# Cache pages fetched by 32 indirect DMAs from row numbers made on the chip, in place of 192 page copies with a register load each

## The chip, the cores and the metric

The kernel runs on one core of a Trainium2 chip. The metric is the device time of one execution in microseconds (us), from the first to the last instruction of the program and the little around it. The engines are TensorE (PE), VectorE (DVE), ScalarE (ACT), GpSimd (POOL) and SyncE (SP); each runs its own list of instructions in order, and they wait for each other through semaphores.

## The reference

One layer of a decoder, run for a prompt of 256 tokens and for 8 sampled requests of 8 tokens each, which share all weights. In the attention of the sampled requests, the past (1024 tokens for each request) lies in 8 pages of 128 tokens, and a page table says where each logical page is stored:

```python
kidx_past = cache_kidx[page_table].reshape(b, past, IDX_DIM)
kidx_all = jnp.concatenate([kidx_past, ki], axis=1)
# _dsa_attend: scores of all keys by the indexer, then the 256 best, then attention over these
score = jnp.einsum('bths,bth->bts', jax.nn.relu(s), wi) * (N_IDX_HEADS ** -0.5)
_, idx = lax.top_k(score, topk)
rows = _take(page_table, pi // PAGE_SIZE) * PAGE_SIZE + pi % PAGE_SIZE
k_sel = jnp.where(in_past, k_pool[rows], _take(k, ni))
v_sel = jnp.where(in_past, v_pool[rows], _take(v, ni))
logits = jnp.einsum('btkgd,btskd->btkgs', qg, k_sel) * (HEAD_DIM ** -0.5)
out = jnp.einsum('btkgs,btskd->btkgd', jax.nn.softmax(logits), v_sel)
```

Around it stand a norm, one input projection, a recurrent branch, the merge of the two branches, an output projection, a mixture of 32 experts and a per-layer embedding. All is in float32.

## The kernel before

All 320 tokens (256 prompt, 64 sampled) go through the core together. A weight matrix is split into a high part (ACT, `high`, line 1581) and a low part (DVE, line 1838, or POOL, line 1211), and TensorE multiplies in three passes (line 1335: 48 matmuls of 320 columns for one block of 128 output channels, a "unit"; a unit is issued as two halves of 24). The weights come over SP's queue into a ring of two slots. Projections that aren't split (`brr`, `bra`) are line 1322, 16 matmuls to a unit.

The order of the work from the recurrent branch to the merge is written out by `schedule`: the steps of the attention are listed, and units of the projections are put between them with `fill_in`. All engines follow that one list, each in its own way. The steps of the sampled requests are:

- `si_t`, `si_s`, `si_w` (lines 1408, 1420, 1428): index keys of two requests at a time are transposed, multiplied and weighted, for four pairs p = 0 to 3. ACT copies the transposed keys (lines 1695 and 1696), DVE doubles them (line 1965). The buffer `kx_raw` holds two pairs, so the keys of pair p >= 2 may be fetched when pair p - 2 has been transposed (`si_tmm`).
- `sc`, `tk`, `sel`: the scores go to SBUF (line 1970), and 32 rounds of DVE's max instruction find the threshold of the 256 best.
- for each of the 8 requests b: `sa_t` (line 1483) transposes the keys of one half, ACT copies them into `KT` (line 1736), `sa_l` (lines 1497 and 1500) makes the logits of all 1088 keys with the selection added as a bias, DVE takes the maximum (line 2025), ACT the exponential (line 1746), DVE scales by the sum (lines 2030 and 2031), `sa_p` (line 1511) transposes the probabilities, ACT copies them, `sa_v` (lines 1522 and 1525) multiplies by the values.

TensorE's list for one request is: one half unit, `sa_l(b)`, `sa_t(2b+2)`, two half units, `sa_p(b)`, one half unit, `sa_v(b)`, `sa_t(2b+3)`. A "round" below is this piece, counted from one `sa_t` behind `sa_v` to the next; the half units in it are sometimes units of `brr`. `k_r` holds the keys of one request in two halves and `v_r` the values of one request. So a half of the keys of request b + 1 may be fetched when that half of b has been transposed (`sa_tmm`), and the values of b when `sa_v(b-1)` is done (`sa_vmm`).

The pages are fetched by POOL. For each page it loads the page's number from the table in DRAM into a register and issues one copy of the page, 128 tokens onto 128 partitions:

```python
def page(b, g):
    return pool.value_load(A["page_table"][b:b + 1, g:g + 1], min_val=0, max_val=A["cache_k"].shape[1] - 1)
...
for g in range(4 * hf, 4 * hf + 4):
    r = page(b, g)
    pool.dma_start(k_r[:, g, :],
                   A["cache_k"][0, bass.ds(r, 1)].rearrange("a p h d -> (a p) (h d)")
                   ).then_inc(k_in[hf], 16)
```

That is 64 copies each of index keys (line 1193, 32 KB), keys (line 1221) and values (line 1232, 128 KB both). In the loop over the requests POOL's list is keys(b+1, first half), values(b), keys(b+1, second half). Between the index keys and that loop, POOL also makes the low part of some weight tiles (line 1211, `low`), and the pages of request 0 are fetched between them.

## Time and profile before

| | |
|---|---|
| median of 3 runs | 2076.3 us (2074.49 to 2110.14) |
| the profiled execution: its time, its span | 2102.68 us, 2101.0 us |
| mean granted clock of TensorE in it | 0.914 |
| busy: PE, PEld, DVE, ACT, POOL | 89%, 75%, 55%, 41%, 9% |
| read from HBM, written | 353.15 MB, 10.72 MB |

### The profile page before, as it was taken

Reading aid. Unit: us, or ns where it says so; the run is one execution under the profiler, and the core shown is the slowest. Engines: PE = TensorE matmul, PEld = TensorE weight load, DVE = VectorE, ACT = ScalarE, POOL = GpSimd, SP = SyncE. Lnnn points to the kernel's source line nnn. Section 1 sums busy time; section 2 is a strip of 40 time slices with the busy share of each in tenths; the row PEclk is TensorE's granted clock in tenths of the full one; section 3 lists DMA queues with packets and bytes.
Section 4 is the critical chain, followed back from the end, with each engine's and each line's share of the span. In section 5 each row is a group of like instructions: output and inputs, shape, how many; then the busy total and the mean of one; then the engine's idle time right before and its main releaser. Section 6 shows DMA issues by size and latency. Waiting matters only on the chain.

```text
span 2101.0 us, 26096 instructions
## 1 busy us (share of the span) xinstructions
PE 1874.3 (89%) x9628; PEld 1571.7 (75%) x9628; DVE 1145.3 (55%) x1375; ACT 870.7 (41%) x987; POOL 190.5 (9%) x235
## 2 busy tenths in 40 slices
PE   5998659748998887899999889999999999997898
PEld 3998448646886666698699768868877886885798
DVE  4875235888842111132343338865883885886532
ACT  4332245454432212232132317735762773774432
POOL 1110113341321212100000000000000000000000
PEclk9999879878999877799999769988997999999999
DMA  7554213323345353356465419975992995997440
GB/s 209 134 136 114 71 50 101 81 78 95 110 135 141 90 140 95 93 150 247 124 174 136 141 40 344 367 250 186 366 364 72 365 370 196 326 366 208 141 125 26
DMA packets 389873, 365.41 MB, mean 174 GB/s; under 512 B 20804, under 2 KB 363892, under 8 KB 388664
## 3 DMA queue, kind: packets, MB, share of 16 engines
q1 hardware_dynamic: 381560, 345.03, 52.7%
q0 software_dynamic: 8192, 18.89, 3.1%
q8 instruction: 62, 1.02, 0.2%
q14 instruction: 59, 0.48, 0.1%
HBM read 353.15 MB, written 10.72 MB: 173 GB/s over the span
## 4 chain that ended last, share of the span: by engine, by line
PE 69%; DVE 10%; POOLq 9%; issue 9%; ACT 2%; DMA 1%; DVEq 0%; POOL 0%; SPq 0%; ACTq 0%
PE psum L1335 18%; PE psum L626 17%; POOLq L1183 8%; PE psum L643 8%; PE psum L699 5%; PE psum L1322 5%; PE psum L609 5%; PE psum L661 2%; PE psum L1263 2%; PE psum L575 1%; PE psum L692 1%; DVE arena L1980 1%; DVE arena L1978 1%; PE psum L1307 1%; ACT weights_high L1581 1%
## 5 line engine op out<-in xcount | busy, mean ns | idle before, releaser
L830 DVE TENSOR_TENSOR weights_low<-arena,weights_high 128x2048 fp32r<-128x2048 f32 x192 | 439.5, 2292 | 81.0 <-ACT weights_high L725 81.0
L1335 PE MATMUL psum<-input_high,weights_high 128*128 128x320 f32 x1264 | 412.5, 326 | 46.0 <-ACT arena L1644 26.4
L725 ACT ACTIVATE weights_high<-arena 128x2048 fp32r<-128x2048 f32 x192 | 367.3, 1916 | 90.8 <-PE psum L626 55.2
L1335 PE MATMUL psum<-input_low,weights_high 128*128 128x320 f32 x1264 | 401.4, 318 | 0.0
L1335 PE MATMUL psum<-input_high,weights_low 128*128 128x320 f32 x1264 | 401.0, 317 | 0.0
L1335 PEld LDWEIGHTS psum<-input_high,weights_high 128*128 128x128 f32 x1264 | 247.4, 196 | 62.8 <-ACT arena L1644 31.7
L1335 PEld LDWEIGHTS psum<-input_low,weights_high 128*128 128x128 f32 x1264 | 247.4, 196 | 1.1
L1335 PEld LDWEIGHTS psum<-input_high,weights_low 128*128 128x128 f32 x1264 | 246.4, 195 | 0.1
L1838 DVE TENSOR_TENSOR weights_low<-arena,weights_high 128x1024 fp32r<-128x1024 f32 x128 | 150.8, 1221 | 107.9 <-ACT weights_high L1581 107.9
L626 PE MATMUL psum<-weights_high,gathered_high 128*128 128x512 f32 x512 | 204.1, 399 | 0.0
L1581 ACT ACTIVATE weights_high<-arena 128x1024 fp32r<-128x1024 f32 x162 | 161.8, 1050 | 94.7 <-PE psum L1335 64.3
L626 PE MATMUL psum<-weights_high,gathered_low 128*128 128x512 f32 x512 | 201.0, 393 | 0.0
L626 PE MATMUL psum<-weights_low,gathered_high 128*128 128x512 f32 x512 | 201.0, 393 | 0.0
L1322 PE MATMUL psum<-arena 128*128 128x320 f32 x512 | 140.6, 434 | 0.0
L1322 PEld LDWEIGHTS psum<-arena 128*128 128x128 f32 x512 | 97.0, 191 | 39.7 <-issue 1.1
L626 PEld LDWEIGHTS psum<-weights_high,gathered_low 128*128 128x128 f32 x512 | 97.1, 190 | 20.6
L626 PEld LDWEIGHTS psum<-weights_high,gathered_high 128*128 128x128 f32 x512 | 97.3, 190 | 20.1 <-issue 0.7
L626 PEld LDWEIGHTS psum<-weights_low,gathered_high 128*128 128x128 f32 x512 | 97.4, 190 | 19.5
L643 PE MATMUL psum<-weights_high,hidden_high 128*128 128x512 f32 x256 | 100.0, 391 | 7.3 <-DVE hidden_low L956 7.3
L609 PE MATMUL psum<-arena 128*128 128x128 f32 (+1 forms) x384 | 105.0, 425 | 0.0
L643 PE MATMUL psum<-weights_high,hidden_low 128*128 128x512 f32 x256 | 99.6, 389 | 0.0
L643 PE MATMUL psum<-weights_low,hidden_high 128*128 128x512 f32 x256 | 99.6, 389 | 0.0
(310 smaller groups left out, 2492.0 us busy)
## 6 DMA issues: line engine op xcount, KB each, us to landing
arena<-in_w SPq DMA_DIRECT2D x384, 512.0 KB, 7.5
arena<-in_w_in SPq DMA_DIRECT2D x64, 1024.0 KB, 5.7
arena<-in_w_out SPq DMA_DIRECT2D x16, 1024.0 KB, 5.9
arena<-in_w_ple_gate SPq DMA_DIRECT2D x16, 1024.0 KB, 6.5
arena<-in_cache_k POOLq DMA_DIRECT2D x64, 128.0 KB, 2.3
arena<-in_w_br_rnn SPq DMA_DIRECT2D x8, 1024.0 KB, 5.8
arena<-in_cache_v POOLq DMA_DIRECT2D x64, 128.0 KB, 2.3
arena<-in_w_br_attn SPq DMA_DIRECT2D x8, 1024.0 KB, 5.4
```

Of the source, the lines that this page charges most:

```text
L609: last = mm(bank(q)[:, P * a:P * (a + 1)], htok[0:n, tt, P * k:P * (k + 1)], S[0:n, tt, :], start=(tt == 0), stop=(tt == 2))
L626: last = mm(bank(e % 2), x[:, c:c + P], y[:, 512 * k:512 * (k + 1)], start=(q == 0 and k == 0 and n == 0), stop=(q == 3 and k == 3 and n = ...
L643: last = mm(bank(4 + n), x[:, P * k:P * (k + 1)], y[:, 512 * n:512 * (n + 1)], start=(e == 0 and k == 0 and a == 0), stop=(e == EPG - 1 an ...
L661: mm(bank(2 + d % 2, T), outst[:, P * d:P * (d + 1)], ST[:], start=True, stop=True).then_inc(s["sc_mm"], 1)
L699: last = mm(bank(j % 2, T), x[:, P * k:P * (k + 1)], y[:], start=(k == 0 and n == 0), stop=(k == KD - 1 and n == 2))
L725: nc.scalar.activation(stage[m % STG][0][:], mslots[m % MRING], ACT.Identity).then_inc(s["high"], 1)
L830: v.tensor_tensor(lo[:], mslots[m % MRING], hi[:].bitcast(F32), ALU.subtract).then_inc(s["split"], 1)
L1183: return pool.value_load(A["page_table"][b:b + 1, g:g + 1], min_val=0, max_val=A["cache_k"].shape[1] - 1)
L1322: last = mm(acc[:, 0:T], w[:, k, :], (rnnT if kind == "brr" else qT)[:, k, :], start=(k == 0), stop=(k == 7))
L1335: last = mm(acc[0:m, 0:T], x[:, P * k:P * k + m], y[:], start=(k == 0 and n == 0), stop=(k == KD - 1 and n == 2))
L1581: nc.scalar.activation(stage[t % 2][0][:, c], slots[n % RING][:, c], ACT.Identity).then_inc(tile_high, 1)
L1838: v.tensor_tensor(lo[:, c], raw[:, c], hi[:, c].bitcast(F32), ALU.subtract).then_inc(tile_split, 1)
```

## The change

A cache is read as rows of several consecutive tokens: 16 rows of 8 tokens to a page for index keys and values, 32 rows of 4 tokens for keys. The table of pages is copied once to all 128 partitions. DVE makes, for each request and each partition d, the row number 16 * page[d // 16] + d % 16 (and twice that, plus 0 or 1, for the two halves of the keys). One indirect DMA then fetches for each partition its row: 8 for the index keys (256 KB each), 16 for the keys (512 KB), 8 for the values (1 MB).

Partition d now holds tokens 8d to 8d + 7 of a request, where before it held token d of each page. So block g of 128 keys is every eighth token, and three places turn the order back or follow it: the scores are written with a step of 8 elements (`sc`), the keys are written into `KT` with a step of 8 (ACT in `sa_t`), and `sa_p` transposes every eighth column of the probabilities.

```diff
@@ -25,6 +25,8 @@
 PAST = 1024
 PAGE = 128
 NPG = PAST // PAGE
+ROWS = P // NPG
+RUN = PAGE // ROWS
 HD = 64
 NH = 16
 NKV = 4
@@ -104,9 +106,11 @@
         for r in range(P):
             rep[b * TS + r % TS, b, r] = 1.0
     iota = np.tile(np.arange(1, P + 1, dtype=np.float32), (P, 1))
+    row_of = (d[:, None] // ROWS == np.arange(NPG)[None, :]) * float(ROWS)
+    row_in = (d % ROWS).astype(np.float32)[:, None]
     parts = [("cos", cos), ("sin", sin), ("rot", rot), ("bones", bones), ("ones", ones), ("ident", ident),
              ("utri", utri), ("tri", tri), ("trib", trib), ("e8", e8), ("mpair", mpair.reshape(P, -1)),
-             ("nk", nk), ("nkb", nkb), ("rep", rep.reshape(P, -1)), ("iota", iota)]
+             ("nk", nk), ("nkb", nkb), ("rep", rep.reshape(P, -1)), ("iota", iota), ("row_of", row_of), ("row_in", row_in)]
     at, n = {}, 0
     for name, a in parts:
         at[name] = (n, a.shape[1])
...
@@ -387,7 +391,9 @@
         ktbuf = take(2 * KEYS)
         top_x = shared + 6144
         xtok = arena[:, shared:top_x].rearrange("p (t d) -> p t d", t=3)
+        pages = nc.alloc_sbuf_tensor_at("pages", [P, NB * NPG], I32, offset=base + 4 * top[0])
         prob = take(KEYS)
+        page_part = prob[:, NB * NPG:2 * NB * NPG].rearrange("p (b g) -> p b g", b=NB)
         probT = take(9 * P)
         score = take(KEYS)
         x0 = arena[:, top[0]:top[0] + KD * T].rearrange("p (k t) -> p k t", k=KD)
@@ -421,6 +427,8 @@
         spt = take(4 * CR).rearrange("p (a c) -> p a c", a=4)
         small = take(64)
         m8 = take(8)
+        page_rows = nc.alloc_sbuf_tensor_at("page_rows", [P, 3, NB], I32, offset=base + 4 * top[0])
+        take(3 * NB)
 
         vec_raw = probT[:, 0:P]
         st_raw = score[:, 0:DR]
...
@@ -1080,6 +1089,8 @@
             for tt in range(2):
                 sp.dma_start(xtok[:, tt, :], A["x_prompt"][0, P * tt:P * (tt + 1), :]).then_inc(x_in, 16)
             sp.dma_start(xtok[0:NS, 2, :], A["x_sample"].rearrange("b t d -> (b t) d")).then_inc(x_in, 16)
+            sp.dma_start(pages[:], A["page_table"].rearrange("(o b) g -> o (b g)", o=1).broadcast_to((P, NB * NPG))
+                         ).then_inc(pages_in, 16)
             rows = [("ln1", V_LN1, 16), ("ln2", V_LN2, 16), ("ln3", V_LN3, 16), ("conv_b", V_CB, 8), ("b_a", V_BA, 8),
                     ("b_x", V_BX, 8), ("lam", V_LAM, 8)]
             for name, at, n in rows:
@@ -1179,20 +1190,25 @@
             nc.gpsimd.memset(wx[:], 0.0).then_inc(zeroed, 1)
             nc.gpsimd.memset(xpad[:], 0.0).then_inc(zeroed, 1)
 
-            def page(b, g):
-                return pool.value_load(A["page_table"][b:b + 1, g:g + 1], min_val=0, max_val=A["cache_k"].shape[1] - 1)
-
+            kidx_rows = A["cache_kidx"][0].rearrange("a (r t) d -> (a r) (t d)", t=RUN)
+            key_rows = A["cache_k"][0].rearrange("a (r t) h d -> (a r) (t h d)", t=RUN // 2)
+            value_rows = A["cache_v"][0].rearrange("a (r t) h d -> (a r) (t h d)", t=RUN)
+
+            def gather(dst, src, which, b):
+
+
+                return pool.indirect_dma_start(
+                    dst, None, src, bass.IndirectOffsetOnAxis(ap=page_rows[:, which, b:b + 1], axis=0))
+
+            pool.wait_ge(rows_ready, 1)
             for p in range(4):
                 if p == 0:
                     pool.wait_ge(xt_cp, KD)
                 if p >= 2:
                     pool.wait_ge(si_tmm, 2 * p - 2)
                 for b2 in range(2):
-                    for g in range(NPG):
-                        r = page(2 * p + b2, g)
-                        pool.dma_start(kx_raw[:, p % 2, b2, g, :],
-                                       A["cache_kidx"][0, bass.ds(r, 1)].rearrange("a p d -> (a p) d")
-                                       ).then_inc(kx_in[p % 2], 16)
+                    gather(kx_raw[:, p % 2, b2].rearrange("p g d -> p (g d)"), kidx_rows, 0, 2 * p + b2
+                           ).then_inc(kx_in[p % 2], 16)
                 if p == 1:
                     pool.wait_ge(spill_out, 16)
                     pool.wait_ge(h_ready, KD)
@@ -1216,21 +1232,15 @@
                     pool.wait_ge(si_tmm, 8)
                 else:
                     pool.wait_ge(sa_tmm, 4 * (b - 1) + 2 * hf + 2)
-                for g in range(4 * hf, 4 * hf + 4):
-                    r = page(b, g)
-                    pool.dma_start(k_r[:, g, :],
-                                   A["cache_k"][0, bass.ds(r, 1)].rearrange("a p h d -> (a p) (h d)")
-                                   ).then_inc(k_in[hf], 16)
+                gather(k_r[:, 4 * hf:4 * hf + 4, :].rearrange("p g d -> p (g d)"), key_rows, 1 + hf, b
+                       ).then_inc(k_in[hf], 16)
 
             def values(b):
                 if b == 0:
                     pool.wait_ge(pbias_ready, 2)
                 else:
                     pool.wait_ge(sa_vmm, b)
-                for g in range(NPG):
-                    r = page(b, g)
-                    pool.dma_start(v_r[:, g, :], A["cache_v"][0, bass.ds(r, 1)].rearrange("a p h d -> (a p) (h d)")
-                                   ).then_inc(v_in, 16)
+                gather(v_r.rearrange("p g d -> p (g d)"), value_rows, 0, b).then_inc(v_in, 16)
 
             for what, i in pool_steps:
                 if what == "split":
@@ -1397,7 +1407,7 @@
                 if c == 2:
                     return
                 if c == 0:
-                    pe.wait_ge(kx_in[p % 2], 16 * 16 * (p // 2 + 1))
+                    pe.wait_ge(kx_in[p % 2], 16 * 2 * (p // 2 + 1))
                 n = 2 * p + c
                 if n == 0:
                     pe.wait_ge(pi_read, 2)
@@ -1470,7 +1480,7 @@
 
             def sa_t(x):
                 b, hp = divmod(x, 2)
-                pe.wait_ge(k_in[hp], 16 * 4 * (b + 1))
+                pe.wait_ge(k_in[hp], 16 * (b + 1))
                 if x == 0:
                     pe.wait_ge(pa_lg, 8)
                 elif x >= 3:
@@ -1507,14 +1517,14 @@
                     pe.wait_ge(sa_kcp, 4 * b + 6)
                 if b:
                     pe.wait_ge(sa_out, b)
+                past = prob[:, 0:PAST].rearrange("r (p g) -> r g p", g=RUN)
                 for g in range(8):
-                    nc.tensor.transpose(bank(2 + g // 4)[:, P * (g % 4):P * (g % 4 + 1)], prob[:, P * g:P * (g + 1)],
-                                        ident)
+                    nc.tensor.transpose(bank(2 + g // 4)[:, P * (g % 4):P * (g % 4 + 1)], past[:, g, :], ident)
                 nc.tensor.transpose(bank(4)[0:NS, 0:P], prob[:, PAST:KEYS], ident).then_inc(sa_pmm, 1)
 
             def sa_v(b):
                 pe.wait_ge(sa_pT, b + 1)
-                pe.wait_ge(v_in, 16 * NPG * (b + 1))
+                pe.wait_ge(v_in, 16 * (b + 1))
                 for j in range(2):
                     out = bank(4)[:, 64 * j:64 * (j + 1)]
                     for g in range(9):
@@ -1733,7 +1743,8 @@
                         act.wait_ge(sbias_ready, 1)
                     else:
                         act.wait_ge(sa_lmm, b)
-                    nc.scalar.activation(KT[:, j, 512 * hp:512 * (hp + 1)], bank(2 + s % 2),
+                    dst = KT[:, j, 0:PAST].rearrange("d (p g) -> d g p", g=RUN)[:, 4 * hp:4 * hp + 4, :]
+                    nc.scalar.activation(dst, bank(2 + s % 2).rearrange("d (g p) -> d g p", g=4),
                                          ACT.Identity).then_inc(sa_kcp, 1)
 
             def sa_l(b):
@@ -1794,6 +1805,20 @@
             dve.wait_ge(pre_t, 2)
             v.tensor_copy(stT[:], bank(3)[:, 0:256].rearrange("p (c s) -> p c s", c=CR)).then_inc(pre_cp, 2)
 
+            def page_row_numbers():
+
+                dve.wait_ge(pages_in, 16)
+                dve.wait_ge(consts_in, 32)
+                row_of = C("row_of").rearrange("p (b g) -> p b g", b=1).broadcast_to((P, NB, NPG))
+                row = small[:, 40:48]
+                link(v.tensor_tensor(page_part, pages.rearrange("p (b g) -> p b g", b=NB), row_of, ALU.mult))
+                link(v.tensor_reduce(row, page_part, AX_X, ALU.add))
+                link(v.tensor_scalar(row, row, C("row_in"), None, ALU.add))
+                v.tensor_copy(page_rows[:, 0, :], row)
+                for hf in range(2):
+                    last = v.tensor_scalar(page_rows[:, 1 + hf, :], row, 2.0, float(hf), ALU.mult, ALU.add)
+                last.then_inc(rows_ready, 1)
+
             def decay_rate():
 
                 dve.wait_ge(lam_act, 1)
@@ -1851,6 +1876,7 @@
             low(0)
             normalise(0, x0, V_LN1, G, lambda k: input_low(0, k))
             low(1)
+            page_row_numbers()
             decay_rate()
 
             def rope(t):
@@ -1967,7 +1993,8 @@
 
             def sc(_):
                 dve.wait_ge(si_wmm, 12)
-                v.tensor_copy(score[0:NS, 0:PAST], psum[0:NS, 5:7, :].rearrange("p a b -> p (a b)"))
+                v.tensor_copy(score[0:NS, 0:PAST].rearrange("q (p g) -> q g p", g=RUN),
+                              psum[0:NS, 5:7, :].rearrange("q a (g p) -> q (a g) p", p=P))
                 link(v.tensor_tensor(score[0:NS, PAST:KEYS], bank(7)[0:NS, 0:NS], C("nk")[0:NS], ALU.mult))
                 v.tensor_tensor(score[0:NS, PAST:KEYS], score[0:NS, PAST:KEYS], C("nkb")[0:NS],
                                 ALU.add).then_inc(sc_read, 1)
```

POOL's queue, where the first half of the keys of request 3 ends and the values of request 2 begin, is before (`TENSOR_LOAD`, `REGISTER_ALU` and `ISA` are the register load of one page, with the address worked out; `sa_pv` is the semaphore `sa_vmm`):

```order
L1221 DMA arena<-in_cache_k 128x256
L1183 TENSOR_LOAD in_page_table_ptr [waits sa_pv]
L1183 REGISTER_ALU
L1183 TENSOR_LOAD in_page_table
L1183 ISA x2
L1232 ISA
L1232 DMA arena<-in_cache_v 128x256
```

and in the changed kernel, from the weights' low parts to the values of request 3 (`sa_keys_transposed` is `sa_tmm`, `page_rows` the row numbers):

```order
L1227 TENSOR_TENSOR weights_low<-arena,weights_high 128x1024 [waits weights_high]
L1200 DMA arena<-in_cache_k,page_rows 128x1024 [waits sa_keys_transposed] x3
L1200 DMA arena<-in_cache_v,page_rows 128x2048 [waits sa_pv]
L1200 DMA arena<-in_cache_k,page_rows 128x1024 [waits sa_keys_transposed] x2
L1200 DMA arena<-in_cache_v,page_rows 128x2048 [waits sa_pv]
L1200 DMA arena<-in_cache_k,page_rows 128x1024 [waits sa_keys_transposed] x2
L1200 DMA arena<-in_cache_v,page_rows 128x2048 [waits sa_pv]
```

The six rows of a page stood 16 times in a round, and now a round has three rows. The waits stand where they stood, and the order of keys and values on POOL is the same.

On DVE, behind the low part of the second weight tile and ahead of the decay rates, the changed kernel has

```order
L1863 TENSOR_TENSOR weights_low<-arena,weights_high 128x1024 x2
L1814 TENSOR_TENSOR arena<-pages,arena 128x64
L1815 TENSOR_REDUCE arena<-arena 128x8
L1816 TENSOR_SCALAR arena<-arena 128x8
L1817 CAST page_rows<-arena 128x8
L1819 TENSOR_SCALAR page_rows<-arena 128x8 x2
L1826 TENSOR_SCALAR arena<-arena 128x8
```

where the five lines in the middle are new. TensorE's and ACT's instructions are the same in number and order.

## Rows read from the trace of the kernel before

**Rows 1.** The page, the chain of work that ended last, shares by engine.

```profile
PE 69%; DVE 10%; POOLq 9%; issue 9%; ACT 2%; DMA 1%; DVEq 0%; POOL 0%; SPq 0%; ACTq 0%
```

**Rows 2.** The same chain from 657 to 910 us alone, shares by line.

```profile
by line: POOLq L1183 44.6%; issue 40.5%; PE psum L1335 6.3%; PE psum L1500 1.7%; PE psum L1522 1.3%; POOLq L1221 1.2%; POOLq L1232 1.1%; PE psum L1497 1.0%; DMA arena<-in_cache_k 0.9%; PE psum L1483 0.8%; PE psum L1511 0.4%; PE psum L1525 0
```

**Rows 3.** Waits over the whole span: total us, times, longest.

```profile
PE psum L1408 <- DMA arena<-in_cache_kidx: 32.9, 2, 16.7
PE psum L1522 <- DMA arena<-in_cache_v: 32.1, 5, 8.0
...
PE psum L1483 <- DMA arena<-in_cache_k: 14.3, 6, 7.5
```

**Rows 4.** The register load's line: queue, operation, count, ns min/median/max.

```profile
L1183 POOLq TENSOR_LOAD <-in_page_table_ptr x192: 864/872/3813, 33.1 to 897.0; - x192
```

**Rows 5.** Timeline of POOL: start, us, instruction.

```profile
430.30 2.68 POOL L1211 TENSOR_TENSOR weights_low<-arena,weights_high 128x1024 fp32r<-128x1024 f32 x1 [25.69 <-ACT weights_high L1581]
...
605.60 0.54 POOL L1221 DMA_DIRECT2D arena<-in_cache_k  x1 [1.94 <-issue]
608.09 0.54 POOL L1221 DMA_DIRECT2D arena<-in_cache_k  x1 [1.96 <-issue]
```

**Rows 6.** Windows of the index-key stage: busy us (instructions), clock, DMA share, GB/s.

```profile
216.70:243.80 27.10, 27.10 (x165) 21.35 (x165) 9.13 (x13) 11.78 (x20) 4.81 (x9) 0.99 0.48 128
243.80:260.76 16.96, 0.26 (x3) 0.12 (x1) 0.00 (x0) 0.22 (x1) 3.74 (x7) 0.62 0.05 14
260.76:285.30 24.54, 21.86 (x110) 16.63 (x110) 13.24 (x24) 14.12 (x22) 5.82 (x10) 0.84 0.21 56
```

**Rows 7.** Windows of the loop over the requests: two of seven rounds, the last, all.

```profile
627.00:657.30 30.30, 30.30 (x151) 21.90 (x150) 8.72 (x16) 9.73 (x14) 5.36 (x10) 1.00 0.52 141
657.30:706.90 49.60, 34.33 (x179) 28.90 (x178) 9.25 (x17) 13.17 (x18) 9.66 (x18) 0.81 0.44 130
...
880.30:910.76 30.46, 30.45 (x168) 25.67 (x168) 7.33 (x10) 10.92 (x15) 4.29 (x8) 0.90 0.33 89
627.00:910.76 283.76, 236.83 (x1163) 192.04 (x1162) 53.35 (x88) 76.81 (x109) 53.76 (x100) 0.83 0.40 111
```

**Rows 8.** Pieces of the chain of work: start, us, what.

```profile
72.42 7.04 PE psum L1335 x48
...
610.37 7.04 PE psum L1335 x48
...
618.39 4.31 PE psum L1322 x16
```

**Rows 9.** The page, POOL's DMA queue: packets, MB, share of 16 engines.

```profile
q0 software_dynamic: 8192, 18.89, 3.1%
```

**Rows 10.** Timeline of DVE.

```profile
57.56 0.17 DVE L1804 TENSOR_TENSOR arena<-arena 128x8 f32<-128x8 f32 x1
...
62.13 2.35 DVE L1838 TENSOR_TENSOR weights_low<-arena,weights_high 128x1024 fp32r<-128x1024 f32 x2
...
430.81 2.20 DVE L2062 TENSOR_SCALAR arena<-arena 128x8 f32<-128x8 f32 x1
```

**Rows 11.** Lines whose operands become strided: ns min/median/max.

```profile
L1511 PEld LDWEIGHTS psum<-arena x64: 138/140/143, 617.1 to 902.4; 128*128 128x128 f32 x64
...
L1736 ACT ACTIVATE arena<-psum x32: 586/597/599, 593.0 to 882.3; 128x512 f32<-128x512 f32 x32
```

**Rows 12.** Groups of ACT and DVE from 627 to 910 us: busy us, mean ns.

```profile
L1581 ACT ACTIVATE weights_high<-arena 128x1024 fp32r<-128x1024 f32 x24 | 24.1, 1056 | 7.6 <-DMA arena<-in_w_in 7.6
...
L1746 ACT ACTIVATE arena<-psum,arena 128x1088 f32<-128x1088 f32 x7 | 8.2, 1169 | 55.5 <-DVE arena L2026 55.5
...
L2025 DVE TENSOR_REDUCE arena<-psum 128x1 f32<-128x1088 f32 x7 | 9.0, 1292 | 102.0 <-PE psum L1500 102.0
```

**Rows 13.** Windows of two of the four equal passes over the experts.

```profile
1585.00:1765.00 180.00, 175.12 (x728) 137.88 (x726) 128.20 (x93) 100.92 (x70) 0.00 (x0) 0.91 0.83 280
1765.00:1930.00 165.00, 160.94 (x722) 127.50 (x722) 124.46 (x87) 94.27 (x66) 0.00 (x0) 1.00 0.91 299
```

More of the change, by code:

```diff
@@ L458, in build_program @@
         v8 = take(24).rearrange("p (t n) -> p t n", t=3)
-        w4 = take(4)
+        w4_pc = take(8)
+        w4, pc = w4_pc[:, 0:4], w4_pc[:, 4:7]
         fl = take(32)
-        pc = take(3)
         gg = take(NE)
@@ L490, in build_program @@
         states_out = sem("states_out")
+        pages_in, rows_ready = sem("pages_in"), sem("page_rows_ready")
         kx_in = [sem("index_keys_in_0"), sem("index_keys_in_1")]
```

## The prediction

> **What bounds the kernel now.** I read the page first, and of it the chain of waits. Most of the chain is TensorE at work, but 9% is POOL's queue and another 9% is "issue" [rows 1], though POOL itself is nearly idle. Then I cut the chain to 657 to 910 us: there the register load's line and "issue" are 85% of it, and all of TensorE's lines together a tenth [rows 2]. So in the loop over the sampled requests TensorE follows POOL's queue. One page costs one register load (0.87 us for its first of two table reads [rows 4]) and one copy, which keeps POOL for 0.54 us; the copies start 2.49 us apart [rows 5]. A round has 16 of them, 39.8 us. The table of waits says where TensorE stands still: twice for index keys, 32.9 us in all, five times for values, 32.1 us, six times for keys, 14.3 us [rows 3].
>
> The windows show the two stages. The third pair's index keys may be fetched from 216.7 us on, TensorE works until 243.8 us, and then nothing at all happens for 17 us, with DVE and ACT idle too and the DMA engines 5% busy [rows 6]. So no weights and no vector work are late there; the 16 copies at 2.49 us are. The fourth pair repeats it. In the loop, the seven rounds from 627.0 to 910.8 us take 283.8 us at a mean clock of 0.83 [rows 7]. The first takes 30.3 us with TensorE busy throughout, since POOL was still ahead; the second 49.6 us with 34.3 us busy [rows 7].
>
> **Step 1, the index keys.** 64 of the 192 loads and copies become 8 gathers. For a pair, two gathers have 27.1 us (216.7 to 243.8 [rows 6]) until TensorE asks. What a gather costs POOL isn't in the trace. The nearest row is 0.54 us for a copy with 128 partitions [rows 5]; that is the low bound. As an upper one I take a generation time that grows with the bytes per partition, 16-fold at most from 512 elements against 64 here and 2048 against 256 for values, with a doubling for reading the row numbers: some 9 us. I take the low end, 1 to 2 us, since a gather too has one row for each partition. The transfer: queue 0 moved 18.89 MB in 3.1% of 16 engines' 2101 us [rows 9], which is 65 us of all 16 engines together, 3.4 us for 1 MB. 256 KB then take under 1 us, 1 MB 3.5 us, with some 2 us around them. Both pairs are in time at either bound. The two waits go: −32.9 us [rows 3]. The clock comes back too: the stretch behind the first wait runs at 0.84 and the one ahead of it at 0.99 [rows 6]. A part of that low stretch belongs to a short wait on ACT, which stays, so I take 2 us for each wait, −4 us (0 to −6). Late next are the chains through ACT and DVE, but both engines were idle through the wait, so they were not behind when it began. Sum of step 1: −37 us.
>
> **Step 2, the loop.** Per round, 16 loads and copies (39.8 us of POOL's queue) become 3 gathers. The order on POOL stays, and each gather's wait is one that the page copies had. A value gather may start when `sa_v` of the request before is done and is wanted a round later; so are the key gathers. Three gathers and their transfers, 3 times 1 to 2 us on POOL and 7 us of transfer for 2 MB, fit into a round of some 29 us many times.
>
> Then TensorE's own list sets the round. The first round shows it: 30.3 us with PE at 30.3 busy and the clock at 1.00 [rows 7]. It holds one half unit of the split projection (7.04 / 2 = 3.5 us) and three units of `brr` (4.3 us each) [rows 8]. By the list, the second, fifth, sixth and seventh hold four half units, the third one `brr` and the fourth three. So the rounds are 30.3, 27.9, 28.7, 30.3, 27.9, 27.9 and 27.9 us less one key transposition of 0.9, the latter about 27.0: 200 us in all. I allow 2 us for small seams and take 202. Against 283.8 us that is −82 us. 46 of them are the waits (32.1 + 14.3 [rows 3]), the other 36 the low clock, which now comes after every wait.
>
> What may be late next in a round is the path from the logits to `sa_p`: maximum 1.3, exponential 1.2, two key copies of 0.6, the two halves of a tile's high part (1.1 each), the low part on DVE 2.4, the scaling about 1. Engines overlap in it, and it ends just about as TensorE ends its key transposition and two half units (0.9 + 7.1 us). The last round, at 30.5 us with half units only, has one stretch at the low clock ahead of it and no wait in its later part [rows 7].
>
> **Step 3, what is added.** At the start, SP issues one more small copy, and DVE makes the row numbers in six small instructions, 0.2 to 0.3 us each with their links (a 128x8 one takes 0.17 [rows 10]): 1.5 us. They stand ahead of the low part of tile 2, which began at 62.1 us [rows 10] and is wanted by the unit at 72.4 us [rows 8]. So they are covered by some 7 us of TensorE's work; uncovered they would cost 1.5. POOL waits for them before its first gather, with two memsets behind it, all wanted over 100 us later. I take 0.5 us for all. Between 440 and 500 us the pages of request 0 were fetched, with the low parts of tiles on POOL behind them. These low parts now run earlier. While one runs, small DVE instructions take 2.2 us instead of 0.2 (line 2062 at 430.8 us, within POOL's of 430.3 [rows 5, 10]). New collisions may come and old ones go: −4 to +6, I take +1.5.
>
> Three operands become strided by 8 elements. TensorE loads the probabilities in `sa_p` as stationary operand, 8 a round at 0.14 us; ACT's key copies are 4 a round at 0.6 us [rows 11]. No row shows a step of 8 elements in either. Low bound: nothing. High bound: each takes twice as long. Then `sa_p` has 1.1 us more on the path, and the two key copies between exponential and high part 1.2 us, in rounds where that path has no slack. I lean to the low end, since ACT's copies take 1.2 ns per element at 512 elements and its high parts 1.0 ns at 1024 [rows 11, 12], with no sign that contiguous data go several elements at a time, and count +4 of 0 to +18. The Trainium skill speaks against it: SBUF — State Buffer, in "Door 1: The DMA port swizzle", says that SBUF has lines of 16 bytes and that a step over more than 4 float32 elements pays for each access. By that page the high bound would hold; it gives no time for it, and no run here shows it yet.
>
> **The sum.** −37 − 82 + 0.5 + 1.5 + 4 = −113 us. Against the profiled execution's own 2102.7 us (span 2101.0) it gives 1989.7 us. The median of the runs is 26.4 us shorter. Of the four equal passes over the experts one takes 180 us at a clock of 0.91 and another 165 us at 1.00 [rows 13]; such a difference may come or stay away in an execution, and the change doesn't touch it. The stages of the sum are set by POOL's queue, which has no such levels, so I take the same 113 us off the median: **1963 us**.
>
> **The rivals.**
>
> Strided operands pay in full. Twice the time for both kinds of row is 2.3 us a round instead of the 0.6 in the sum, for seven or eight rounds, and 1.2 for the copy of the scores: 1963 + 16 = 1979 us. For it: the page's rule. Against it: the time per element of ACT's rows, as above, and that loading the stationary operand overlaps matmuls, so that a part of its growth is hidden.
>
> The softmax path holds the round. If high part, low part and scaling line up badly without POOL's slack, TensorE waits some 4 us before `sa_p` in each of seven rounds: 1963 + 28 = 1991 us. For it: the path has almost no slack in rounds with half units. Against it: the fast first round had no wait at all [rows 7].
>
> The clock doesn't come back. If TensorE stays at 0.83 in the loop, say for other small waits, only the 46 us of waits are won: 1963 + 36 = 1999 us. Against it: 0.99 to 1.00 in the stretches that have no wait [rows 6, 7].
>
> Slower: POOL spends long on each gather. Row numbers come from SBUF, one for each partition, and a row of values is 8 KB; if POOL works through it piece by piece, the round is three gathers long. It decides from 40.5 / 3 = 13.5 us a gather, 25 times the copy's 0.54 us. At 20 us a round takes 60 us, 7 x 60 − 283.8 = +136 us, the index keys gain nothing, and the time is 2212 us. For it: the trace has no indirect DMA. Against it: 0.54 us for 128 partitions.
>
> **How the numbers follow.** The sum as forecast 0.65; strided in full 0.12; softmax path 0.12; clock stays 0.07; slow gathers 0.04. The forecast case alone spans 1940 to 1978, by the bounds of the clock (2), the collisions (−5.5 to +4.5), the strides (−4 to +14) and the seams. The range that leaves out the slowest cases and a little of the rest is 1940 to 2005. A time within 2% of before, about what a measurement of this kernel can tell from no change, would be above 2035. None of the first four cases reaches it, so faster by over 2% has 0.93, within 2% 0.03 for a mixture of misses, slower 0.04.
>
> **What the profile after should show.** No wait of lines 1408, 1483 and 1522 on a cache transfer; POOLq gone from the chain; the loop's seven rounds at 27 to 31 us each with the clock near 1.00; gathers of 1 to 3 us on POOL that land some 5 us after issue; 0.14 and 0.6 us for the rows of line 1511 and 1736 if strides are free, and up to twice that if not. The forecast is wrong if a gather takes over 9 us, if a new wait stands ahead of `sa_p`, or if the stretch from 340 to 600 us grows.

## The result and the profile after

The changed kernel takes 2012.0 us (median of 10 runs, 1995.9 to 2018.4), the kernel before 2093.3 us beside it (10 runs, 2073.7 to 2116.3). The ratio is 0.964, 95% interval 0.959 to 0.969: **faster by 3.6%**, where 1963 us and thus 5.5% was forecast, and 7 us above the upper end of the range. The profiled execution after took 1996.17 us (span 1994.3), 106.5 us less than the profiled one of before (2102.7); the forecast for this pair was −113.

The page first, the chain of work that ended last, by engine, and POOL's queue:

```profile
PE 82%; DVE 12%; ACT 3%; issue 2%; DMA 1%; DVEq 0%; POOL 0%; SPq 0%; ACTq 0%
...
q0 software_dynamic: 4096, 18.88, 2.7%
```

POOL's queue, 9% of the chain before [rows 1], is gone, and "issue" fell from 9% to 2%. The same 18.9 MB come in half the packets [rows 9]. The timeline of POOL shows what a gather costs it, here the values of request 1 and the second half of the keys of request 2 (counted from 0):

```profile
598.40 0.94 POOL L1200 DMA_INDIRECT arena<-in_cache_v,page_rows  x1 [15.80 <-PE psum L1535]
599.64 0.94 POOL L1200 DMA_INDIRECT arena<-in_cache_k,page_rows  x1 [0.30 <-issue]
```

0.94 us, whether the rows are 8 KB (values) or 4 KB (half the keys), and 1.24 us from one start to the next, against 2.49 us a page before [rows 5]. For comparison two more windows of the kernel before, the whole index-key stage and the stretch behind the loop (us, busy time of PE, PEld, DVE, ACT and POOL with instructions, clock, DMA share, GB/s):

```profile
206.80:339.10 132.30, 88.15 (x485) 69.61 (x483) 51.19 (x89) 52.05 (x82) 20.30 (x34) 0.83 0.25 66
...
910.70:2101.00 1190.30, 1134.29 (x5517) 944.52 (x5516) 693.74 (x657) 543.21 (x472) 0.00 (x0) 0.94 0.68 223
```

And the same stretches after, with the loop over the requests between them, its first and second round, and the loop as a whole:

```profile
210.60:307.60 97.00, 84.58 (x486) 68.10 (x483) 51.34 (x77) 52.10 (x82) 6.90 (x6) 0.93 0.34 93
...
598.10:628.80 30.70, 30.70 (x153) 22.13 (x152) 9.27 (x16) 11.50 (x14) 2.82 (x3) 1.00 0.61 179
628.80:658.45 29.65, 28.52 (x177) 23.74 (x176) 8.00 (x13) 15.10 (x18) 2.82 (x3) 1.00 0.56 176
...
598.10:805.20 207.10, 203.68 (x1163) 161.64 (x1162) 53.25 (x88) 89.04 (x109) 16.91 (x18) 1.00 0.50 152
805.20:1994.30 1189.10, 1135.91 (x5517) 938.19 (x5516) 693.81 (x657) 543.07 (x472) 0.00 (x0) 0.95 0.68 223
```

Index keys: 132.3 to 97.0 us. Loop: 283.7 to 207.1 us, clock 0.83 to 1.00, and the second round, 49.6 us before [rows 7], is 29.65. Stage by stage the two profiled executions differ like this (boundaries are the first `si_t`, the end of the index-key steps, the first `sa_t`, and the ends of the first and the last `sa_v`):

| stretch | before | after | difference | forecast |
|---|---|---|---|---|
| start, to the first `si_t` | 206.8 | 210.6 | +3.9 | +0.5 |
| index keys | 132.4 | 97.0 | −35.4 | −37 |
| to the first `sa_t` | 252.4 | 254.9 | +2.5 | +1.5 |
| `sa_t` to `sa_v` of request 0 | 35.5 | 35.5 | 0 | 0 |
| loop, strided operands in it | 283.7 | 207.1 | −76.6 | −82 + 4 |
| all behind it | 1190.3 | 1189.2 | −1.1 | 0 |

The last line looks like nothing and isn't. The chain of work after, in a pass over the experts (start, us, what), has matmuls of 512 columns in groups of 24 and gathering matmuls in groups of 96:

```profile
1340.21 5.56 PE psum L652 x24
1345.77 5.55 PE psum L635 x24
1351.53 5.59 PE psum L635 x24
...
1470.47 16.91 PE psum L618 x96
1640.25 29.94 PE psum L618 x96
```

The kernel before has, in the same stretch:

```profile
1342.11 5.44 PE psum L643 x24
1347.55 5.44 PE psum L626 x24
1353.21 5.47 PE psum L626 x24
```

That is 227 ns a matmul, and 5.55 to 5.59 us after is 231 to 233 ns, for lines that the diff doesn't touch. The x96 groups run at either level of TensorE's clock: 16.91 us at 2.4 GHz, 29.94 where the granted clock is 1.2. Of the four passes, three had the long one in the profiled execution before and two after.

**How times are compared below.** Each run has its span and mean granted clock; 2 x (1 − clock) x span is its time at the lower level. Over 73 executions of the kernel before (one more, of 6900.6 us, is left out), the span grows by 0.45 us for each microsecond at the lower level. I call span less 0.45 times that the *levelled* span. It is 1936.9 ± 0.6 us for the kernel before (73 executions, mean 352 us at the lower level) and 1895.6 ± 1.1 for the changed one (18, 251 us); ± is the 95% interval of the mean. It tells kernels with the same waits apart to some 2 to 3 us, where plain medians of a few runs, with 13 us for each pass that begins slowly, can't. The factor itself isn't sharp: the 18 executions of the changed kernel alone give 0.38, and with it the differences below move by up to 2.2 us. Before against after it says nothing, since time spent waiting at the lower level costs nothing.

### The profile page after: what moved, and what is told of

It is laid out like the page before. It is cut to its first block, busy times and chain, and to the rows that moved or that the text cites. A ratio compares the mean times of both kernels' runs of the same rounds, so it can differ in the third digit from the quotient of the medians.

```text
span 1994.3 us, 24602 instructions
## 1 busy us (share of the span) xinstructions
PE 1842.2 (92%) x9628; PEld 1535.0 (77%) x9628; DVE 1158.4 (58%) x1381; ACT 886.0 (44%) x987; POOL 118.5 (6%) x75
## 4 chain that ended last, share of the span: by engine, by line
PE 82%; DVE 12%; ACT 3%; issue 2%; DMA 1%; DVEq 0%; POOL 0%; SPq 0%; ACTq 0%
PE psum L1345 22%; PE psum L635 18%; PE psum L652 8%; PE psum L1332 7%; PE psum L708 6%; PE psum L618 5%; PE psum L670 2%; PE psum L1510 2%; PE psum L1273 2%; PE psum L1532 1%; PE psum L584 1%; PE psum L1507 1%; PE psum L701 1%; DVE weights_low L1863 1%; DVE arena L2007 1%
## 5 line engine op out<-in xcount | busy, mean ns | idle before, releaser
L1345 PE MATMUL psum<-input_high,weights_high 128*128 128x320 f32 x1264 | 407.8, 323 | 47.3 <-ACT arena L1654 25.5
L1345 PE MATMUL psum<-input_low,weights_high 128*128 128x320 f32 x1264 | 397.3, 314 | 0.0
L1345 PE MATMUL psum<-input_high,weights_low 128*128 128x320 f32 x1264 | 396.9, 314 | 0.0
L1227 POOL TENSOR_TENSOR weights_low<-arena,weights_high 128x1024 fp32r<-128x1024 f32 x34 | 82.8, 2456 | 233.1 <-ACT weights_high L1591 233.0
```

The lines of the kernel that those rows point to most:

```text
L1227: nc.gpsimd.tensor_tensor(lo[:, c], raw[:, c], hi[:, c].bitcast(F32), ALU.subtract).then_inc(tile_split, 1)
L1345: last = mm(acc[0:m, 0:T], x[:, P * k:P * k + m], y[:], start=(k == 0 and n == 0), stop=(k == KD - 1 and n == 2))
```

## The experiments

**The changed kernel and the one before, run again.** No edit.

> The changed kernel again, unedited. Theory 'placement' (the constants grew by 9 columns, all behind them in SBUF moved by 64 bytes, and the 512-column matmuls over the experts take longer for it): those matmuls at 394 ns median again, where the kernel before has 389. Theory 'chance' (only the number of low-clock stretches differs between executions): 389 or 394 as it comes, and one to four of the four passes begin with 29 to 30 us instead of 17 us for the gathering matmuls. Both: index keys and loop as in the first trace (about 207 us for seven rounds), ratio to before about 0.964.

> The kernel before again, unedited, for a second trace. Theory 'queue' (POOL's register loads take longer in the profiled execution or vary, so that the timed ones have a shorter loop): seven rounds clearly under 283.8 us, 260 or less. Theory 'chance': 280 to 287 us, and what differs is the number of passes that begin at the low clock (three of four in the first trace). Ratio 1.000.

2014.2 us (2010.4 to 2017.6, 6 runs), ratio 0.962 (0.956 to 0.968); and 2099.6 us (12 runs), ratio 1.003 (0.997 to 1.008). The medians hold. The kernel before had 2095.7 us in the 23 runs beside these, with a spread from 2073.7 to 2120.9: the 2076.3 us of three runs that the forecast started from lies near its bottom. In e4's trace the loop takes 287.4 us (283.7 in the first), so nothing speaks for a shorter loop in the timed executions, and the theory 'queue' falls. In e1 the x24 groups are long again and in e4 short again, so this isn't chance.

**Where the buffers stand.** The new columns `row_of` and `row_in` make the constants 9 words longer, rounded up 16, and each buffer behind them moves 16 words (64 bytes): H, G with `gathered` and `hidden` in them, and the third of the three expert weight buffers, while the first two lie ahead of the constants and stay. Here the columns get a place of their own, far behind:

```
-        n_const = sum(w for _, w in const_at.values())
+        n_const = const_at["row_of"][0]
...
+        row_const = take(9)
```

> The changed kernel with the 9 columns for the row numbers in a place of their own, so that every other buffer stands where it stood in the kernel before. 'Placement': the 512-column matmuls at 389 ns, about 13 us less than the changed kernel, ratio about 0.958. 'Chance': no difference from the changed kernel, ratio about 0.964.

(Not printed in either excerpt: the changed kernel also joins two small buffers, `w4` and `pc`, to save 8 words; e2 parts them again, e3 joins them as well.) And the kernel before with the shift:

```
         const = take(n_const)
+        take(16)
```

> The kernel before with 16 unused float32 columns (64 bytes) behind the constants, nothing else changed in what is done. 'Placement': the 512-column matmuls at 394 ns and about 13 us more than before, ratio about 1.006. 'Chance': 389 ns, ratio 1.000.

e2: 1988.7 us (6 runs, mean 230 us at the lower level), ratio 0.947 (0.939 to 0.956); levelled 1886.6 ± 2.2, 9.0 us less than the changed kernel, where some 13 were expected. e3: 2112.9 us (12 runs), ratio 1.009 (1.004 to 1.014); levelled 1946.9 ± 2.0, 10.0 us more than before. The chains, of e2 first and then of e3:

```profile
1342.38 5.44 PE psum L653 x24
1347.82 5.44 PE psum L636 x24
1353.48 5.47 PE psum L636 x24
```

```profile
1342.11 5.59 PE psum L627 x24
1347.70 5.56 PE psum L644 x24
1353.26 5.54 PE psum L627 x24
```

So the place costs some 10 us, in either kernel.

**Which operand.** Three kernels take it apart. First, in the changed kernel, `gathered` and `hidden` moved to 128 words from their old place:

```
-        hidT = [halves(f"hidden_{i}", g_at + 3776 + 512 * i, F) for i in range(2)]
+        hidT = [halves(f"hidden_{i}", g_at + 3888 + 512 * i, F) for i in range(2)]
...
-        hg = halves("gathered", h_at, 2048)
+        hg = halves("gathered", h_at + 112, 2048)
```

> The changed kernel, with only the two groups of buffers that the 512-column matmuls over the experts stream (the gathered tokens and the hidden values, high and low parts) moved by 112 columns, so that they start at a multiple of 512 bytes (hidden: 256) from the arena's start as in the kernel before; weights and all else stay shifted by 64 bytes. Theory 'streamed operand': the matmuls at 389 ns, passes over the experts as in e2, ratio 0.947 to 0.955. Rival 'other operands' (the weights' third buffer, or what DVE and ACT write meanwhile): 394 ns, ratio about 0.963 as the changed kernel.

(These two are the stationary operands of the matmuls, by the order of the arguments; the weights are streamed.) 2019.1 us (6 runs), ratio 0.965 (0.960 to 0.969). By its median the edit brings nothing, where 0.947 to 0.955 was expected. Levelled it is 1890.2 ± 2.1, 5.4 less than the changed kernel (3.2 with a factor of 0.38); these six executions had 282 us at the lower level. Its chain shows a mixture:

```profile
1350.10 5.47 PE psum L635 x24
1355.57 5.53 PE psum L652 x24
1361.11 5.49 PE psum L635 x24
```

The starts of single matmuls, 12 to a weight buffer, tell more. In e5, with the first two weight buffers, 226 to 229 ns for `gathered` and mostly 231 to 232 for `hidden`, and 230 to 231 with the third; in the changed kernel 233 with the first two and, with the third, 228 (`gathered`) or 230 to 231 (`hidden`); in e2 and before mostly 226 to 227 in all three. So in the changed kernel the third buffer, which moved along with the stationary operands, is the least disturbed one. That suggests that it is the place of the two operands relative to one another that counts. Two kernels test it: in the changed kernel 16 words more for `gathered` and `hidden` (32 in all), and in the kernel before 16 words for these two alone, with no weight buffer moved:

```
-        hg = halves("gathered", h_at, 2048)
+        hg = halves("gathered", h_at + 16, 2048)
```

> The changed kernel, with the stationary operands of the experts' matmuls (gathered, hidden) moved 16 further words, so that they stand 32 words (128 bytes) behind their place in the kernel before; the third weight buffer keeps its 16 words. In the traces so far the start-to-start distance of these matmuls is 227 ns where stationary and streamed operand stand as before or 128 words apart from that, 233 ns where the stationary one alone is 16 words off (two of the three weight buffers of the changed kernel), and 228 to 229 ns where both are 16 words off (its third buffer). Theory 'relative place in units of 128 bytes': the first two buffers go back to 227 ns, the third stays near 230; a pass gets 1.6 us shorter, all four 6 to 7 us, granted clock being equal. Theory 'units of 512 bytes': 231 to 234 ns in all three, and no gain.

> The kernel before, with nothing moved but the stationary operands (gathered and hidden, 16 words on). Theory 'relative place': 233 ns from start to start in all three weight buffers, so 6.5 ns x 576 matmuls x 4 passes = 15 us longer than before at equal granted clock. Rival 'the shifted third weight buffer is what costs': 227 ns throughout, and before's time.

e9: 2117.7 us (10 runs), ratio 1.008 (1.003 to 1.013), levelled 1952.0 ± 1.4, which is **15.1 us more** than before, with 15 expected; 233 ns with all three weight buffers. The third buffer, the joined `w4` and `pc`, and all other buffers stand as before in e9 and so are cleared, and the relative place stands. Why it matters, these runs don't show. e8: 232 to 234 ns nearly throughout, levelled 1896.7 ± 1.2, 1.1 more than the changed kernel and not told apart from it: 128 bytes apart are as bad as 64, so the theory of units of 128 bytes falls; 512 bytes are good for `gathered` (e5). Its median, 1996.7 us (5 runs, ratio 0.956), is 17 us below e1's all the same, with 226 us at the lower level against 260. The chains, of e9 and e8:

```profile
1344.72 5.60 PE psum L643 x24
1350.32 5.59 PE psum L626 x24
```

```profile
1343.06 5.59 PE psum L652 x24
1348.65 5.57 PE psum L635 x24
```

**The start.** The chain of the kernel before at the third unit of the split projection:

```profile
64.31 7.04 PE psum L1335 x48
```

Then the timeline of the changed kernel: DVE, with one of its small instructions behind the row numbers and the low part after them, POOL, and TensorE at the same unit:

```profile
62.08 2.93 DVE L1835 TENSOR_SCALAR arena<-arena 128x8 f32<-128x8 f32 x1
...
65.53 1.22 DVE L1863 TENSOR_TENSOR weights_low<-arena,weights_high 128x1024 fp32r<-128x1024 f32 x1
```

```profile
62.69 1.82 POOL L1215 MEMSET arena<- 128x2048 f32 x1
64.43 0.54 POOL L1216 MEMSET arena<- 128x512 f32 x1
```

```profile
66.89 0.61 PE L1345 MATMUL psum<-input_high,weights_high 128*128 128x320 f32 x1 [3.06 <-DVE weights_low L1863]
```

The low part, at 62.13 before [rows 10], comes 3.4 us later: 1.0 us for the six new instructions and 2.8 for one of 128x8 that takes 2.93 us in place of 0.17, less 0.5 by which DVE was earlier in this execution. POOL's memsets, which now follow four gathers, fall on the long one: it ends at 65.01 us, the second memset at 64.97. DVE's small instructions beside the first three gathers, 57.8 to 61.4 us, take 0.17 to 0.23 us, so it isn't the gathers. TensorE then stands for 3.06 us ahead of its third unit, and runs that unit at a granted clock of 0.82, in 8.74 us where before took 7.04:

```profile
66.89 8.74 PE psum L1345 x48
```

The start itself varies from execution to execution: DVE's first low part begins anywhere from 54.2 to 58.2 us. Counted from there to the first `si_t`, it is 152.1 and 152.2 us in the two traces of the kernel before, and 156.4 and 156.6 in the two of the changed one: 4.4 us. The experiment holds the gathers, and so the memsets, back until the small chain is through:

```
             pool.wait_ge(rows_ready, 1)
+            pool.wait_ge(lam_dve, 2)
```

> The changed kernel, with POOL's first gather (and so its two memsets behind the index keys) held until DVE has made the decay rates. Theory 'collision': the DVE instruction of 2.9 us at 62 us is back at 0.2, the third unit starts near 64 instead of 66.9 us, TensorE's wait of 3.1 us before it is under 1, and all later stages come 2.5 to 3 us earlier. Rival 'row numbers': the six new DVE instructions alone make the delay, the collision is hidden, and the gain is under 1 us. In the total either is below what the timing can tell.

2009.0 us (4 runs), ratio 0.957 (0.951 to 0.964), levelled 1891.8 ± 0.3: 3.8 less. All of DVE's small instructions take 0.17 to 0.24 us, the wait ahead of the third unit is 0.19 us, the waits for low parts fall back to before's 7.7 us, and the stretch from the first low part to the first `si_t` is 152.1 us again. The unit starts at 66.64 us and not near 64, since DVE's first low part was 2.6 us later in this execution. The six new instructions are still there, so they alone cost nothing; they used up the slack. The table of waits, of the changed kernel and of e6:

```profile
PE psum L1345 <- DVE weights_low L1863: 10.5, 4, 5.2
```

```profile
PE psum L1346 <- DVE weights_low L1864: 7.7, 4, 5.2
```

**Index keys by pages again, the loop by gathers.** Each pair's two gathers become 16 register loads and page copies, and the scores are copied in the old order:

```
-                    gather(kx_raw[:, p % 2, b2].rearrange("p g d -> p (g d)"), kidx_rows, 0, 2 * p + b2
-                           ).then_inc(kx_in[p % 2], 16)
+                    for g in range(NPG):
+                        r = pool.value_load(...)
+                        pool.dma_start(kx_raw[:, p % 2, b2, g, :], ...).then_inc(kx_in[p % 2], 16)
```

> The changed kernel with the index keys fetched as before (64 register loads and page copies, scores copied without a step); keys and values by gathers. Theory 'two separate queues of waits': the two waits of 16 to 17 us in the index-key stage are back, that stage is some 35 us longer than in the changed kernel, the loop stays at 207 us, ratio about 0.980. Rival 'shared': POOL, freed in the loop alone, would move the rest, and the stage is under 20 us longer.

2045.2 us (4 runs), ratio 0.975 (0.968 to 0.981): 31 us above e1. The table of waits has the wait of before [rows 3] again, nearly in full, and `sa_v` to `sa_v` the loop takes 207.1 us, unchanged:

```profile
PE psum L1423 <- DMA arena<-in_cache_kidx: 31.4, 2, 15.9
```

The index-key stage itself is 133.2 us, 36 longer than in the changed kernel (35 expected), and from DVE's first low part to the first `si_t` it is 152.6 us, since no small DVE instruction is stretched there. The two halves of the change are thus independent: about 31 us of the time are the index keys', the rest the loop's.

**The strided write.** ScalarE writes the transposed keys in the order in which they come. The keys' order is then not that of the scores' columns, so that part of the computation is left out:

```
-                    dst = KT[:, j, 0:PAST].rearrange("d (p g) -> d g p", g=RUN)[:, 4 * hp:4 * hp + 4, :]
+                    dst = KT[:, j, 512 * hp:512 * (hp + 1)]
```

> The changed kernel with ScalarE writing the transposed keys in the order in which they come, 512 elements in a row, in place of every eighth element; the keys' order is then not that of the scores' columns, which leaves that part of the computation out. Theory 'the strided write costs': ScalarE's key copies take 0.60 us again in place of 1.09, the waits of 1.13 us ahead of the transposes in three of the rounds shrink, and the loop gets 3 to 7 us shorter. Rival 'the strided reads of tensor and vector cost': ScalarE's rows shorten and the loop stays at 207.

The line of the key copies, in the changed kernel and in e11 (ns min/median/max):

```profile
L1747 ACT ACTIVATE arena<-psum x32: 1085/1157/1245, 564.0 to 779.1; 128x512 f32<-128x512 f32 x32
```

```profile
L1746 ACT ACTIVATE arena<-psum x32: 586/594/600, 564.2 to 775.7; 128x512 f32<-128x512 f32 x32
```

The waits ahead of the transposes, in the changed kernel and in e11, and e11's loop:

```profile
PE psum L1522 <- DVE arena L2058: 3.4, 3, 1.1
```

```profile
PE psum L1522 <- DVE arena L2057: 0.5, 3, 0.2
```

```profile
597.98:802.00 204.02, 203.52 (x1162) 161.80 (x1162) 53.24 (x88) 76.18 (x109) 16.87 (x18) 1.00 0.51 154
```

1157 ns against 594, the loop 207.1 against 204.0 us. So the write costs ScalarE twice the time and the loop 3 us, by the two traces; levelled it is 1892.5 ± 2.9 (4 runs, ratio 0.966), 3.1 less, which those few runs barely tell from nothing, and the median, 2011.2, shows none of it.

**Two kernels that put the cures together.** e10 has e2's and e6's edits; e12 those, and the keys kept in the order of the gathers from scores to probabilities, in which the softmax is the same and no operand is strided:

```
-                past = prob[:, 0:PAST].rearrange("r (p g) -> r g p", g=RUN)
+                past = prob[:, 0:PAST].rearrange("r (g p) -> r g p", g=RUN)
...
-                v.tensor_copy(score[0:NS, 0:PAST].rearrange("q (p g) -> q g p", g=RUN),
-                              psum[0:NS, 5:7, :].rearrange("q a (g p) -> q (a g) p", p=P))
+                v.tensor_copy(score[0:NS, 0:PAST], psum[0:NS, 5:7, :].rearrange("p a b -> p (a b)"))
```

> The changed kernel with both of its side costs taken away: the nine new columns in a place of their own, so that every other buffer stands as before, and the gathers of index keys issued only when VectorE's small chain is through. If the two costs add up: 8.6 us less for the place and 3 to 4 for the start at equal granted clock, so a median of 1985 to 2000, ratio 0.943 to 0.953. If the late gathers only shift the time (index keys wanted sooner), a wait of tensor on the index keys appears and the gain is 8.6 us alone.

> The changed kernel with all three side costs taken away: the nine columns in a place of their own, the index-key gathers behind VectorE's small chain, and the keys of a request kept in the order in which the gathers bring them (sample g of every partition, then g + 1) from the index scores through the logits to the probabilities, so that no operand has a step of 8 elements. If the costs add up: the loop at 204 us without the waits of 1.1 us, and 3 us less than with the first two cures alone, at equal granted clock; a median of 1980 to 1998, ratio 0.942 to 0.952. If the strided reads on tensor and vector had a price of their own too, another 1 to 2 us go.

e10: 1985.5 us (6 runs), ratio 0.950 (0.943 to 0.957); levelled 1882.7 ± 1.2, 12.9 less than the changed kernel (9.0 and 3.8 separately). e12: **1973.2 us** (1967.8 to 2003.5, 6 runs), ratio 0.943 (0.937 to 0.949); levelled 1879.3 ± 0.9, another 3.4 less. Its median is below the 1980 to 1998 expected, its ratio inside. It beats both kernels; its loop and its load of the probabilities:

```profile
599.84:803.51 203.67, 203.20 (x1163) 161.37 (x1162) 53.25 (x88) 76.22 (x109) 16.90 (x18) 1.00 0.51 155
```

```profile
L1525 PEld LDWEIGHTS psum<-arena x64: 138/140/143, 589.9 to 795.1; 128*128 128x128 f32 x64
```

The same load in the changed kernel, with its step of 8 elements:

```profile
L1522 PEld LDWEIGHTS psum<-arena x64: 185/193/207, 588.1 to 796.8; 128*128 128x128 f32 x64
```

## Why the prediction was wrong

The mechanism was right at both of its places, and the sum against the profiled execution was off by 6 us in 113. That closeness is luck in part: a cost of some 10 us that the sum hadn't was hidden by a slow pass fewer. The time was 49 us off, and the steps that failed are these.

**"so I take the same 113 us off the median": the base.** Three runs gave 2076.3 us; the ten beside the result gave 2093.3, and all 73 2095.8. That is 17 to 20 of the 49 us. The page had the warning: the profiled execution was 26 us longer, and the two pass windows [rows 13] showed 180 and 165 us for equal work. I read this as something that "may come or stay away", and took the best case as the norm. With the ten-run base the same sum gives 1980 us. The reason given, that stages set by POOL's queue have no such levels, left out that 40 of the 113 us were the clock's. The range had no term for the base either, though its three runs lay 36 us apart; nor does its "1940 to 1978" follow from the bounds named for it, which give 1952 to 1984 before the seams.

**No term for where the buffers stand: +9 to +10 us.** The prediction has the new columns nowhere and takes what stands where it stood. e2, e3 and e9 show what they cost by moving all that follows: 231 to 233 ns instead of 227 for most of the 2304 matmuls of 512 columns (576 in each of four passes). In the profiled pair it hides behind one slow pass fewer: −1.1 us for the last stretch is about +10 for the place and −11 for 24 us less at the lower clock.

**Step 3, the start: +3.9 for +0.5.** "is wanted by the unit at 72.4 us" named the wrong unit. The row at 72.42 in [rows 8] was read as the next unit behind the low part. The chain has another at 64.31, which starts as the low part's first half is done, about 1 us of slack, not 7. I had the other half in hand too: a small DVE instruction stretched to 2.2 us under POOL [rows 5, 10]. I used it for the middle and not for the start, where the two memsets, in the prediction only as "wanted over 100 us later", fell on it; and the clock dip behind the wait, 1.7 us, was in no term. e6 takes these 3.8 us back.

**Step 1, the index keys: −35.4 for −37.** Right. The waits are gone, the clock in the stage rose from 0.83 to 0.93, and e7 has 31 us for it alone.

**Step 2, the loop, and the strides: −76.6 for −82 + 4.** Right to 1.4 us. 207.1 us is 5 more than the 202 counted (200 by TensorE's own list, 2 for seams). e11 and e12 give 3 of it to the strided key copy; the rest is the list, which was 203 us and not 200: in e12 the loop takes 203.67 us with TensorE busy for 203.20. The low bound was wrong for ScalarE's rows: 1.16 us against 0.60, the doubling called the high bound, and a copy of the scores on DVE of 2.02 us against 1.21. By the page SBUF — State Buffer of the Trainium skill ("Door 1: The DMA port swizzle"), a step over more than 4 float32 elements pays at each access; it names a penalty and no factor, so the doubling was mine and not the page's. ScalarE's rows agree with a penalty. TensorE's stationary load agrees only in part, 193 ns for 140. On the path, though, most of the doubling is covered, in four of seven rounds all of it: 3.1 us against the 16 of the rival.

**The rivals.** The softmax path held three rounds for 1.1 us each, not seven for 4, and by e11 the strided copy was behind that: 0.2 us each without it. The clock came back in the loop (1.00). A gather takes POOL 0.94 to 1.21 us, so the slow case was far off; the value taken, 1 to 2 us, was good.

**What stays open.** Profile to profile the change is −106.7 us, run to run (means of 73 and 18) −86.6. Of the 20 us between, 14 are that the profiled execution after had 219 us at the lower level where the mean is 251, and 4 that the one before had 361 where the mean is 352. So of the 49 us, the base is some 20, the terms ahead of the last stretch 7, the place 10, and what is left over, some 12, I put down to a larger share of slow passes than the profiled pair had; it is a remainder, not a measurement. Changed kernels with the old place have 220 to 230 us (e2, e10, e12), those with the new one 247 to 282 (the changed kernel, e5, e6, e11), but e8 226; and e9, with 233 ns in all its weight buffers, has 353 us where the kernel before has 352. Whether the place also brings more slow passes, or this is the luck of 4 to 18 executions each, these runs don't settle.

## What to carry to other kernels

An edit that adds a few words in the middle of a memory plan moves everything behind it; put new words at the end, or look at untouched lines for a change of 1 to 2%. Before the sum goes on a median, look at how many executions it stands on and whether equal stages differ within one profile; that difference is the width of the base. When a producer is delayed, find the first consumer by following the chain from that very row, and check what a moved instruction of a neighbouring engine will fall on.

## What the runs showed of the hardware

- Matmuls of 512 float32 columns follow each other at 227 ns where stationary and streamed operand stand as in the kernel before, at 232 to 234 ns where their relative place is 64 or 128 bytes off, and at 228 to 231 ns where both moved by 64 bytes together; 512 bytes off gives 226 to 229 ns for one stationary operand (`gathered`) and mostly 231 to 232 for the other (`hidden`). The single row's median goes from 389 to 394 ns. The reason is open.
- One indirect gather of 128 rows keeps POOL for 0.94 to 0.96 us in most cases (up to 1.21), whatever the row's length between 2 KB and 8 KB; a page with its register load took 2.49 us.
- ScalarE's copy of 128x512 from PSUM takes 0.59 us written in a row and 1.16 us with a step of 8 elements; loading a stationary operand of 128x128 with that step 193 ns in place of 140; DVE's copy of 64x1024 2.02 us in place of 1.21.
- Two memsets on POOL, 1.82 and 0.54 us long and done at 64.97 us, go with a DVE instruction of 128x8 that takes 2.93 us in place of 0.17 and ends at 65.01; moved away (e6), they leave it at 0.17.
